# A decoder step's closing LayerNorm: tokens moved to the partitions before the statistics

## The chip, the core and the metric

The kernel runs on one core of one Trainium2 chip. The metric is device time in microseconds (us): the median of three runs. Each program is also run once under the hardware profiler; times inside a run are counted from the start of that profile's span. The engines are named as in the profile: PE (TensorE), PEld (its weight loads), DVE (VectorE), ACT (ScalarE), POOL (GpSimd) and SP (the engine that issues most DMAs).

## The reference

Two layers are applied to 1024 prompt tokens and 32 sample tokens (8 sequences of 4), model width 1024. Each layer ends with an MLP and a LayerNorm; the change touches the last of these LayerNorms alone, whose result is the output.

```python
x = _layer_norm(DN_ALPHA * x + mix, p['ln_mix_g'][i], p['ln_mix_b'][i])
hid = jnp.square(jax.nn.relu(x @ p['ffn_w1'][i]))
x = _layer_norm(DN_ALPHA * x + hid @ p['ffn_w2'][i], p['ln_ffn_g'][i], p['ln_ffn_b'][i])

def _layer_norm(x, g, b):                       # over the last axis, 1024 features
    mu = jnp.mean(xf, axis=-1, keepdims=True)
    var = jnp.mean(jnp.square(xf - mu), axis=-1, keepdims=True)
    y = (xf - mu) * lax.rsqrt(var + LN_EPS) * g + b
```

`y_prompt` is (1, 1024, 1024), `y_sample` is (8, 4, 1024), both float32.

## The kernel before

The residual stream lies transposed in SBUF: `X[128, 8, 1056]`, features on the 128 partitions in 8 tiles, the 1056 tokens along the free axis. The tokens are worked in three chunks of 352 columns (`ch[c]`, `CW` = 352). Each engine has its own instruction stream, written out by hand; semaphores with absolute counts order them.

The MLP runs in 8 blocks of 512 hidden features (`ffn_pe`, `ffn_act`, `ffn_dve`). In the last block (`last=True`) the second product goes chunk by chunk: 3 chunks x 4 units (`by_chunk(c, u)`), each unit two halves of 12 matmuls (a product split in three, by high and low parts of both operands). A half's 128x352 result lands in a PSUM bank: 6 and 7 for odd units, `2c` and `2c+1` for even ones. DVE adds each half to `X` (`add`, L1006); PE may start a unit only once the adds of the unit two before it are done (`F.acc`).

Between these units the closing LayerNorm `ln_f1` is woven in, with the features on the partitions (`ln_pe`, `ln_dve`, `ln_act`). For each chunk PE sums `X` over the partitions by matmuls with a block of ones (`group_sums`, 8 matmuls, which the trace shows as 16), ACT copies the partial sums out, PE sums them again and spreads the mean over all partitions, DVE subtracts it from 8 tiles (`ln_center`, L473), ACT squares them (`ln_square`), PE sums twice again (`ln_var_part`, `ln_var_sum`), ACT takes the root of the variance (`ln_sqrt`), DVE inverts it (`ln_inverse`, L491) and multiplies (`ln_scale`, L498), and ACT applies gain and bias, which lie on the partitions (`ln_affine`, L504).

Only then are the tokens turned to rows: `y_turn` transposes one block of 128 tokens (the ninth, `t = 8`, has 32) in 8 PE transposes into a pair of banks, ACT and DVE copy one bank each to `YR` (`y_left` L591, `y_right` L595), and SP sends the block out (L2182). Chunk 0 has its LayerNorm done while PE still multiplies; of chunk 1 the last parts and of chunk 2 the whole follow behind the last product, and 7 of the 9 turns behind these.

Of the kernel before, what the change touches and what calls it, by code (L numbers as in the profile page):

```python
# [46 lines left out]
def wait(eng, sem, val):  # L47

    if isinstance(val, int) and val <= 0:
        return  # L50
    eng.wait_ge(sem, val)


def program(nc, a, o):
    with ExitStack() as ctx:
# [198 lines left out]
        TR = at("TR", [P, 3, 2, CW], F32, O_T + 6 * CW * 4)  # L254
        HR = at("HR", [P, 4, TOK], F32, O_H + UNIT // 2)
        O_TE = O_T + 12 * CW * 4
        assert O_TE <= O_U + KT * CW * 4 - 1024
        QKP = at("QKP", [P, NJ, 4, 4], F32, O_TE)
        WKR = at("WKR", [P, NJ, 4, 4], F32, O_U + KT * CW * 4 + 2 * CW * 4)
# [192 lines left out]
        def ln_var_part(pe, L, c):  # L452
            pe.wait_ge(L.sq, L.b + c + 1)
            group_sums(pe, L, 2 * c + 1, lambda k: SQ[:, k])
# [33 lines left out]
        def ln_inverse(dve, L, c):  # L488
            dve.wait_ge(L.sd, L.b + c + 1)
            wait(dve, L.norm, L.b + c)  # L490
            dve.reciprocal(RST[:], SD[:]).then_inc(L.rst, 1)  # L491
# [54 lines left out]

        def ln_dve(dve, L, add, n, split=True):

            def low(c, *ms):
                for m in ms if split else ():  # L550
                    ln_low(dve, L, X, c, m)
            for c in range(3):
                add(c, 0)
                if c:
                    ln_center(dve, L, X, c - 1)
                if c == 2:
                    low(0, 0)
                for u in range(1, n):
                    if n == 4 and u == 2 and c == 2:
                        low(0, 1)  # L560
                    add(c, u)
                if c == 1 or n == 4 and c == 2:
                    ln_inverse(dve, L, c - 1)
                if c == 1:
                    ln_scale(dve, L, X, 0)
            if n == 2:
                low(0, 1)
            ln_center(dve, L, X, 2)
            if n == 2:
                ln_inverse(dve, L, 1)  # L570
            ln_scale(dve, L, X, 1)
            low(1, 0, 1)

        YBANK = (6, 0, 2)

        def y_rows(t):
            return slice(0, P if t < 8 else NDEC)

        def y_turn(pe, t):

            m = P if t < 8 else NDEC
            pe.wait_ge(ln_f1.y, ln_f1.y0 + 2 * ((t * P + m + CW - 1) // CW))
            wait(pe, e_y, t - 2)
            wait(pe, e_yb, t - 2)
            for k in range(KT):
                mm = pe.transpose(ps[0:m, YBANK[t % 3] + k // 4, (k % 4) * P:(k % 4 + 1) * P], X[:, k, t * P:t * P + m], ident[:])
            mm.then_inc(t_y, 1)

        def y_left(act, t):
            act.wait_ge(t_y, t + 1)  # L590
            act.copy(YR[y_rows(t), t, 0:512], ps[y_rows(t), YBANK[t % 3], :]).then_inc(e_y, 1)  # L591

        def y_right(dve, t):
            dve.wait_ge(t_y, t + 1)
            dve.tensor_copy(YR[y_rows(t), t, 512:1024], ps[y_rows(t), YBANK[t % 3] + 1, :]).then_inc(e_yb, 1)  # L595

        def ln_act(act, L, g, b, n, split=True):

            ln_part_out(act, L, 0, 0)
            ln_square(act, L, X, 0)  # L600
            ln_part_out(act, L, 0, 1)
            ln_sqrt(act, L, 0)
            ln_part_out(act, L, 1, 0)
            if n == 4:
                ln_affine(act, L, 0, 0, g, b, split)
                ln_affine(act, L, 0, 1, g, b, split)
                ln_square(act, L, X, 1)
                ln_part_out(act, L, 1, 1)
                ln_sqrt(act, L, 1)
                ln_part_out(act, L, 2, 0)  # L610
                ln_square(act, L, X, 2)
                for t in () if split else (0, 1):
                    y_left(act, t)
                ln_affine(act, L, 1, 0, g, b, split)
                ln_part_out(act, L, 2, 1)
                if not split:
                    ln_sqrt(act, L, 2)
                ln_affine(act, L, 1, 1, g, b, split)
            else:
                ln_affine(act, L, 0, 0, g, b, split)  # L620
                ln_square(act, L, X, 1)
                ln_affine(act, L, 0, 1, g, b, split)
                ln_part_out(act, L, 1, 1)
                ln_part_out(act, L, 2, 0)
                ln_sqrt(act, L, 1)
# [102 lines left out]
        def ffn_pe(pe, l, b, first, last, before=None):  # L728
# [49 lines left out]
            if last:  # L778
                def by_chunk(c, u, between):
                    i = 4 * c + u  # L780
                    if u == 0:
                        hidden_ready(c)
                    if i >= 2:
                        pe.wait_ge(F.acc, acc0 + 2 * (i - 1))
                    unit(c, u, i, lambda h: bank_of(c, u, h), between)
                ln_pe(pe, (ln_f0, ln_f1)[l], by_chunk, 4, F.acc, acc0)
                free_panels(pe, F.mm, mm0 + 36, 1)
                return
            if first:
# [146 lines left out]
        def ffn_dve(dve, l, b, first=False, last=False):  # L936
# [62 lines left out]
            if plain:  # L999
                def add(c, u):  # L1000
                    i = 4 * c + u if last else 3 * u + c
                    for h in range(2):
                        dve.wait_ge(F.mm, mm0 + 12 + 2 * i + h + 1)
                        x = X[:, 2 * u + h, ch[c]]
                        bank = bank_of(c, u, h) if last else 2 * c + h
                        dve.tensor_tensor(x, x, ps[:, bank, 0:CW], ALU.add).then_inc(F.acc, 1)  # L1006
                if first:
                    for u in range(4):
                        for c in range(3):
                            add(c, u)  # L1010
                    return
                ln_dve(dve, (ln_f0, ln_f1)[l], add, 4, split=(l == 0))
                return

            def add(g, name, h, c, bank, after=None):
# [1012 lines left out]
        def _(sp):  # L2028
# [146 lines left out]
            with sp.Fori(1, FB - 1) as b:  # L2175
                ffn_loads(sp, 1, b)
            ffn_loads(sp, 1, FB - 1, True)
            for t in range(9):
                sp.wait_ge(e_y, t + 1)
                sp.wait_ge(e_yb, t + 1)  # L2180
                dst = o["y_prompt"][0, t * P:(t + 1) * P] if t < 8 else o["y_sample"].rearrange("b t d -> (b t) d")
                sp.dma_start(dst, YR[y_rows(t), t]).then_inc(y_out, 16)  # L2182
            sp.wait_ge(y_out, 16 * 9)
# [9 lines left out]
        def _(pool):  # L2193
# [92 lines left out]
            with pool.Fori(1, FB - 1) as b:  # L2286
                ffn_splits(pool, 1, b)
            ffn_splits(pool, 1, FB - 1, True)


        @block.tensor
        def _(pe):
# [224 lines left out]
            with pe.Fori(1, FB - 1) as b:  # L2517
                ffn_pe(pe, 1, b, False, False)
            ffn_pe(pe, 1, FB - 1, False, True)
            y_turn(pe, 0)  # L2520
            y_turn(pe, 1)
            ln_var_part(pe, ln_f1, 2)
            ln_var_sum(pe, ln_f1, 2)
            pe.wait_ge(ln_f1.rst, ln_f1.b + 2)
            for t in range(2, 9):
                y_turn(pe, t)


# [1 line left out]
        def _(act):  # L2530
# [163 lines left out]
            with act.Fori(1, FB - 1) as b:  # L2694
                ffn_act(act, 1, b)
            ffn_act(act, 1, FB - 1, last=True)
            ln_act(act, ln_f1, R_FFNG + 1, R_FFNB + 1, 4, split=False)
            for m in range(2):
                ln_affine(act, ln_f1, 2, m, R_FFNG + 1, R_FFNB + 1, split=False)
            for t in range(2, 9):  # L2700
                y_left(act, t)


        @block.vector
        def _(dve):
# [260 lines left out]
            with dve.Fori(1, FB - 1) as b:  # L2966
                ffn_dve(dve, 1, b)
            ffn_dve(dve, 1, FB - 1, last=True)
            y_right(dve, 0)
            y_right(dve, 1)  # L2970
            ln_inverse(dve, ln_f1, 2)
            ln_scale(dve, ln_f1, X, 2)
            for t in range(2, 9):
                y_right(dve, t)


# [28 lines left out]
```

## Time and profile before

| | us |
|---|---|
| median of 3 runs | 3124.09 (3124.02 to 3124.42) |
| the profiled execution | 3122.82 |
| its span, first to last instruction | 3121.1 |
| PE busy in the span | 3010.2 (96%) |
| DVE busy | 1685.3 (54%) |
| ACT busy | 887.3 (28%) |
| POOL busy | 1064.5 (34%) |

The profiled execution is 1.27 us under the median, and 1.72 us of it lie outside the span. PE is busy nearly all through; the exception that matters here is the end of the span. Idle time of an engine that nobody waits for costs nothing, so the rows below are read for the chain of waits at the end, and for the cost of single instructions.

### The profile page before, as it was taken

The numbers are of one execution on the slowest core, as the hardware profiler recorded it, in microseconds if no ns is written. First come the engines' busy times: TensorE is split into PE (matmuls) and PEld (weight loads), VectorE is DVE, ScalarE is ACT, GpSimd is POOL, SyncE is SP. The second block draws the span as 40 slices with busy tenths as digits, with TensorE's granted clock in tenths as the row PEclk, the third lists the DMA queues.
The fourth block names the chain that finished last, engine by engine and source line by source line (L and its number), as shares of the span: only waits on it lengthen the run. The fifth ranks groups of instructions, "written<-read, shape, count | busy, mean of one in ns | idle before, by whom it ended". The sixth has DMA issues, their size and how long they took to land.

```text
span 3121.1 us, 51017 instructions
## 1 busy us (share of the span) xinstructions
PE 3010.2 (96%) x19736; PEld 2795.9 (90%) x19736; DVE 1685.3 (54%) x2558; ACT 887.3 (28%) x1571; POOL 1064.5 (34%) x739
## 2 busy tenths in 40 slices
PE   7998899999999999999989999999999999999997
PEld 7885789999999999999967878787998999999996
DVE  3877445544444455443358687878227344444445
ACT  4000542222222224111144444444006122222213
POOL 2232023555556432333201110112323355655540
PEclk9999999999999999999999999999999999999999
DMA  7555211111111113333255564747311111111111
GB/s 215 146 144 140 80 50 41 42 44 49 47 54 47 54 43 136 104 106 113 84 183 211 206 226 177 270 147 282 117 42 41 45 51 54 47 40 40 47 54 56
DMA packets 277974, 317.98 MB, mean 102 GB/s; under 512 B 25877, under 2 KB 217621, under 8 KB 276610
## 3 DMA queue, kind: packets, MB, share of 16 engines
q1 hardware_dynamic: 257577, 250.01, 25.9%
q10 hardware_dynamic: 12960, 40.04, 3.3%
q0 software_dynamic: 7296, 25.96, 2.4%
q8 instruction: 100, 1.64, 0.2%
q14 instruction: 41, 0.34, 0.0%
HBM read 224.63 MB, written 92.19 MB: 102 GB/s over the span
## 4 chain that ended last, share of the span: by engine, by line
PE 77%; DVE 10%; ACT 5%; issue 4%; DMA 1%; PEld 1%; POOL 0%; SPq 0%; ACTq 0%; DVEq 0%; another core or an unknown queue 0%; POOLq 0%; PEldq 0%
PE ps L421 19%; PE ps L422 18%; PE ps L423 18%; PE ps L806 3%; PE ps L805 3%; PE ps L807 3%; PE ps L2344 2%; PE ps L1396 2%; PE ps L1439 1%; DVE CB L2768 1%; DVE CT L1833 1%; PE ps L1405 1%; DVE RST L1997 1%; PE ps L1406 1%; PE ps L1407 1%
## 5 line engine op out<-in xcount | busy, mean ns | idle before, releaser
L421 PE MATMUL ps<-AH,WH 128*128 128x352 f32 x3072 | 999.4, 325 | 5.1 <-POOL WL L408 2.5
L423 PE MATMUL ps<-AH,WL 128*128 128x352 f32 x3072 | 985.6, 321 | 0.0
L422 PE MATMUL ps<-AL,WH 128*128 128x352 f32 x3072 | 985.6, 321 | 0.0
L421 PEld LDWEIGHTS ps<-AH,WH 128*128 128x128 f32 x3072 | 576.9, 188 | 30.6 <-issue 22.6
L422 PEld LDWEIGHTS ps<-AL,WH 128*128 128x128 f32 x3072 | 577.9, 188 | 1.1 <-issue 0.3
L423 PEld LDWEIGHTS ps<-AH,WL 128*128 128x128 f32 x3072 | 577.3, 188 | 0.0
L406 POOL TENSOR_SCALAR WH<-RAW 128x1024 fp32r<-128x1024 f32 x152 | 180.7, 1189 | 955.6 <-PEq L428 753.9
L408 POOL TENSOR_TENSOR WL<-RAW,WH 128x1024 fp32r<-128x1024 f32 x152 | 401.8, 2644 | 12.7
L1020 DVE TENSOR_TENSOR X<-X,ps 128x352 f32<-128x352 f32 x432 | 225.3, 521 | 264.4 <-PE ps L807 133.9
L920 ACT ACTIVATE SGF<-ps 128x352 f32<-128x352 f32 x192 | 88.9, 463 | 679.7 <-PE ps L423 679.6
L421 PE MATMUL ps<-HH,WH 128*128 128x352 f32 x768 | 250.6, 326 | 0.0
L981 DVE TENSOR_TENSOR HR<-SGF 128x352 f32<-128x352 f32 x144 | 92.8, 644 | 288.4 <-ACT SGF L920 286.5
L423 PE MATMUL ps<-HH,WL 128*128 128x352 f32 x768 | 246.3, 321 | 0.0
L422 PE MATMUL ps<-HL,WH 128*128 128x352 f32 x768 | 246.0, 320 | 0.0
L674 POOL TENSOR_TENSOR WL<-RAW,WH 128x1024 fp32r<-128x1024 f32 x48 | 117.2, 2441 | 182.1 <-ACT WH L700 181.1
L2768 DVE SCALAR_TENSOR_TENSOR CB<-U,PR,CB 128x32 f32<-128x32 f32 (+3 forms) x180 | 156.8, 931 | 0.7
L421 PEld LDWEIGHTS ps<-HH,WH 128*128 128x128 f32 x768 | 144.1, 188 | 5.4 <-issue 4.6
L422 PEld LDWEIGHTS ps<-HL,WH 128*128 128x128 f32 x768 | 144.3, 188 | 0.8
L423 PEld LDWEIGHTS ps<-HH,WL 128*128 128x128 f32 x768 | 144.0, 187 | 0.0
L1439 PE MATMUL ps<-QT,XCH 128*128 128x256 f32 (+1 forms) x640 | 137.0, 358 | 0.0
L690 POOL TENSOR_TENSOR WL<-RAW,WH 128x1024 fp32r<-128x1024 f32 x48 | 117.0, 2437 | 44.9 <-ACT WH L703 43.9
L1439 PEld LDWEIGHTS ps<-QT,XCH 128*128 128x128 f32 x640 | 112.9, 190 | 13.8
(349 smaller groups left out, 5121.4 us busy)
## 6 DMA issues: line engine op xcount, KB each, us to landing
RAW<-in_ffn_w SPq DMA_DIRECT2D x128, 512.0 KB, 3.8
CT<-in_state_mlstm_C SPq DMA_DIRECT2D x32, 1024.0 KB, 5.5
out_C_s<-CT SPq DMA_DIRECT2D x32, 1024.0 KB, 6.0
RAW<-in_ml_w_in SPq DMA_DIRECT2D x32, 512.0 KB, 4.0
RAW<-in_conv_w_pw SPq DMA_DIRECT2D x24, 512.0 KB, 8.3
STK<-u_scratch SPq DMA_DIRECT2D x64, 184.0 KB, 3.9
xc_scratch<-XC ACTq DMA_DIRECT2D x16, 528.0 KB, 2.7
so_scratch<-SO ACTq DMA_DIRECT2D x16, 528.0 KB, 3.7
```

The lines of the kernel that those rows point to most:

```text
L406: pool.tensor_scalar(WH[:, k % 4], RAW[:, k % 2], 1.0, 0.0, ALU.mult, ALU.add).then_inc(w_hi, 1)
L408: pool.tensor_tensor(WL[:, k % 4], RAW[:, k % 2], WH[:, k % 4].bitcast(F32), ALU.subtract).then_inc(w_split, 1)
L421: pe.matmul(ps[:, bank, 0:CW], wh[:, k, cols], hi[:, k, cs], start=(k == 0), stop=False)
L422: pe.matmul(ps[:, bank, 0:CW], wh[:, k, cols], lo[:, k, cs], start=False, stop=False)
L423: mm = pe.matmul(ps[:, bank, 0:CW], wl[:, k, cols], hi[:, k, cs], start=False, stop=(k == nk - 1))
L674: pool.tensor_tensor(WL[:, 2 * g % 4], raw, WH[:, 2 * g % 4].bitcast(F32), ALU.subtract).then_inc(w_split, 1)
L690: pool.tensor_tensor(WL[:, (2 * g + 1) % 4], raw, WH[:, (2 * g + 1) % 4].bitcast(F32), ALU.subtract).then_inc(w_split, 1)
L805: pe.matmul(ps[:, bank, 0:CW], wh, hi(k), start=(start and k == 0), stop=False, skip_group_check=True)
L806: pe.matmul(ps[:, bank, 0:CW], wh, lo(k), start=False, stop=False, skip_group_check=True)
L1020: dve.tensor_tensor(x, x, ps[:, bank, 0:CW], ALU.add).then_inc(F.acc, 1)
L1439: mm = pe.matmul(ps[:, 3 + q % 2, o_:256], xch(h)[:, dt, i * P:(i + 1) * P], QT[:, dt, tc * 256 + o_:tc * 256 + 256], start=(dt == 0), sto ...
L2768: ins = dve.scalar_tensor_tensor(y, x(t), w, y, ALU.mult, ALU.add)
```

## The change

Each block of tokens is turned first, as soon as its chunk's sums are complete, and the LayerNorm is done on rows: tokens on the partitions, features along the free axis.

- `GB` holds gain and bias as rows, spread over all partitions by two DMAs of 512 KB behind the last block's weight loads on SP; DVE waits for them before the first `add` of the last block.
- PE turns blocks 0 to 4 inside units (1,1), (1,3), (2,1), (2,2), (2,3), between their two halves; blocks 5 to 8 behind the last unit. All statistics matmuls of `ln_f1` go.
- DVE, per block: two `bn_stats` of 512 columns from PSUM and a `bn_aggr` (`y_stats`), then (x - mean) * gain from PSUM to `YR` (`y_gain`, a `scalar_tensor_tensor` of 1024 columns) and a reciprocal of one column.
- ACT, per block: a `Sqrt` of one column (`y_root`). For blocks 0 to 6 ACT also scales the row by the reciprocal (`y_scale`) and POOL adds the bias (`y_bias`).
- For blocks 7 and 8 DVE does the last two steps in one instruction (`y_end`).

```diff
+        GB = at("GB", [P, 2, D_MODEL], F32, O_U)
...
-        YBANK = (6, 0, 2)
+        YBANK = (0, 0, 0, 2, 0, 2, 4, 6, 0)
+        YPREV = {1: 0, 2: 1, 4: 2, 5: 3, 8: 4}
+        YTURN = {(1, 1): 0, (1, 3): 1, (2, 1): 2, (2, 2): 3, (2, 3): 4}
+        YSHARED = range(7)
...
         def y_turn(pe, t):
-            pe.wait_ge(ln_f1.y, ln_f1.y0 + 2 * ((t * P + m + CW - 1) // CW))
-            wait(pe, e_y, t - 2)
-            wait(pe, e_yb, t - 2)
+            chunks = (t * P + m + CW - 1) // CW
+            pe.wait_ge(ff[1].acc, ff[1].nacc + block_base(FB - 1, 24, 36) + 8 * chunks)
+            if t in YPREV:
+                pe.wait_ge(ln_f1.cent, ln_f1.b + YPREV[t] + 1)
...
+        def y_stats(dve, t):
+            r = y_rows(t)
             dve.wait_ge(t_y, t + 1)
+            for h in range(2):
+                ins = dve.bn_stats(BS[r, t % 2, h], ps[r, YBANK[t] + h, :])
+            ins.then_inc(ln_f1.norm, 1)
+            dve.wait_ge(ln_f1.norm, ln_f1.b + t + 1)
+            dve.bn_aggr(MV[r, t], BS[r, t % 2].rearrange("p h s -> p (h s)")).then_inc(ln_f1.var, 1)
+
+        def y_gain(dve, t):
+            r = y_rows(t)
+            dve.wait_ge(ln_f1.var, ln_f1.b + t + 1)
+            dve.scalar_tensor_tensor(y_out_row(t), y_pair(t), MV[r, t, 0:1], gain_row(0, t), ALU.subtract, ALU.mult).then_inc(ln_f1.cent, 1)
+            dve.wait_ge(ln_f1.sd, ln_f1.b + t + 1)
+            dve.reciprocal(RSD[r, t:t + 1], SDT[r, t:t + 1]).then_inc(ln_f1.rst, 1)
+
+        def y_end(dve, t):
+            r = y_rows(t)
+            dve.wait_ge(ln_f1.rst, ln_f1.b + t + 1)
+            dve.wait_ge(ln_f1.cent, ln_f1.b + t + 1)
+            dve.scalar_tensor_tensor(YR[r, t], YR[r, t], RSD[r, t:t + 1], GB[r, 1], ALU.mult, ALU.add).then_inc(e_yb, 1)
+
+        def y_root(act, t):
+            r = y_rows(t)
+            act.wait_ge(ln_f1.var, ln_f1.b + t + 1)
+            act.activation(SDT[r, t:t + 1], MV[r, t, 1:2], ACT.Sqrt, bias=eps[r]).then_inc(ln_f1.sd, 1)
+
+        def y_scale(act, t):
+            r = y_rows(t)
+            act.wait_ge(ln_f1.rst, ln_f1.b + t + 1)
+            act.wait_ge(ln_f1.cent, ln_f1.b + t + 1)
+            act.activation(YR[r, t], YR[r, t], ACT.Copy, scale=RSD[r, t:t + 1]).then_inc(ln_f1.y, 1)
+
+        def y_bias(pool, t):
+            r = y_rows(t)
+            pool.wait_ge(ln_f1.y, ln_f1.y0 + t + 1)
+            pool.tensor_tensor(YR[r, t], YR[r, t], GB[r, 1], ALU.add).then_inc(e_y, 1)
...
# the last block, PE
-                ln_pe(pe, (ln_f0, ln_f1)[l], by_chunk, 4, F.acc, acc0)
+                    for c in range(3):
+                        for u in range(4):
+                            by_chunk(c, u, turned)
# the last block, DVE
-                ln_dve(dve, (ln_f0, ln_f1)[l], add, 4, split=(l == 0))
+                dve.wait_ge(s_rows, 16 * 20)
+                for c in range(3):
+                    for u in range(4):
+                        add(c, u)
+                        if (c, u) in YTURN:
+                            y_stats(dve, YTURN[c, u])
+                            y_gain(dve, YTURN[c, u])
# SP
             ffn_loads(sp, 1, FB - 1, True)
+            sp.wait_ge(ff[1].mm, ff[1].nmm + block_base(FB - 1, 36, 48))
+            for n, name in enumerate(("ln_ffn_g", "ln_ffn_b")):
+                sp.dma_start(GB[:, n], a[name][1:2].to_broadcast([P, D_MODEL])).then_inc(s_rows, 16)
             for t in range(9):
-                sp.wait_ge(e_y, t + 1)
-                sp.wait_ge(e_yb, t + 1)
+                if t in YSHARED:
+                    sp.wait_ge(e_y, t + 1)
+                else:
+                    sp.wait_ge(e_yb, t - len(YSHARED) + 1)
# behind the last block: POOL, PE, ACT, DVE
+            for t in YSHARED:
+                y_bias(pool, t)
...
+            for t in range(5, 9):
                 y_turn(pe, t)
...
+            for t in range(9):
+                y_root(act, t)
+                if t in YSHARED:
+                    y_scale(act, t)
...
+            for t in range(5, 8):
+                y_stats(dve, t)
+                y_gain(dve, t)
+            y_stats(dve, 8)
+            y_end(dve, 7)
+            y_gain(dve, 8)
+            y_end(dve, 8)
```

The removed lines behind the last block are the calls of `ln_act`, `ln_affine`, `ln_var_part`, `ln_var_sum`, `ln_inverse`, `ln_scale`, `y_left` and `y_right`.

## Rows read from the trace of the kernel before

**Rows 1.** Busy time by stretch: stretch, length, busy us (instructions) per engine, granted PE clock.

```profile
3032.70:3087.10 54.40, 54.35 (x361) 48.73 (x359) 26.50 (x31) 13.70 (x18) 7.30 (x4) 1.00 0.00 1
3087.10:3117.20 30.10, 16.65 (x108) 12.27 (x108) 20.24 (x17) 17.87 (x29) 0.00 (x0) 0.77 0.26 106
```

**Rows 2.** The chain of waits, its end: start, us, what.

```profile
3087.09 0.53 DVE X L1006
...
3087.66 1.44 PE ps L442 x16
...
3106.04 4.70 ACT X L504 x8
...
3111.29 5.12 PE ps L586 x32
...
3116.43 0.68 DVE YR L595
```

**Rows 3.** PE's instructions in order of time, last block: start, us, instruction, count.

```profile
3032.66 0.32 PE L421 MATMUL ps<-HH,WH 128*128 128x352 f32 x1
...
3033.14 0.32 PE L421 MATMUL ps<-HH,WH 128*128 128x352 f32 x1
...
3081.05 1.39 PE L442 MATMUL ps<-SQ,ones_g 128*32 128x352 f32 x16
...
3090.32 1.91 PE L586 MATMUL ps<-ident,X 128*128 128x128 f32 x16
```

**Rows 4.** DVE's groups by line and shape: busy us, mean ns, idle before.

```profile
L595 DVE COPY YR<-ps 128x512 f32<-128x512 f32 x8 | 5.3, 687 | 4.8 <-PE ps L586 4.8
L1725 DVE TENSOR_SCALAR BT<-BT,RT 128x1 f32<-128x1 f32 x4 | 0.9, 214 | 0.1
L1992 DVE TENSOR_TENSOR HT<-HT,ps 128x1024 f32<-128x1024 f32 x16 | 19.4, 1214 | 0.0
L1833 DVE SCALAR_TENSOR_TENSOR CT<-CT,ROWB,ps 128x512 f32<-128x512 f32 x128 | 93.6, 732 | 0.2 <-PE ps L1499 0.2
L2768 DVE SCALAR_TENSOR_TENSOR CB<-U,PR,CB 128x1024 f32<-128x1024 f32 x70 | 94.3, 1347 | 0.0
L491 DVE RECIPROCAL RST<-SD 128x352 f32<-128x352 f32 x12 | 28.2, 2347 | 16.1 <-ACT SD L483 16.1
L1997 DVE RECIPROCAL RST<-SD 128x32 f32<-128x32 f32 x4 | 1.4, 343 | 0.0
```

**Rows 5.** The groups of ACT and POOL that come nearest to the new steps.

```profile
L703 ACT CAST WH<-RAW 128x1024 fp32r<-128x1024 f32 x36 | 37.8, 1049 | 210.0 <-POOL RAW L682 210.0
L1580 ACT ACTIVATE SD<-ps,tiny 128x32 f32<-128x32 f32 x4 | 1.2, 288 | 0.0
L674 POOL TENSOR_TENSOR WL<-RAW,WH 128x1024 fp32r<-128x1024 f32 x48 | 117.2, 2441 | 182.1 <-ACT WH L700 181.1
```

**Rows 6.** SP's issues in order of time: start, us, line, count.

```profile
2990.75 27.39 SPq L398 DMA_DIRECT2D RAW<-in_ffn_w  x4
...
3117.21 0.58 SPq L2182 DMA_DIRECT2D out_y_sample<-YR  x1
```

**Rows 7.** DMA issues of the page: the weight loads, KB each, us to landing.

```profile
RAW<-in_ffn_w SPq DMA_DIRECT2D x128, 512.0 KB, 3.8
```

**Rows 8.** POOL and DVE in order of time, early in the span.

```profile
57.91 2.39 POOL L408 TENSOR_TENSOR WL<-RAW,WH 128x1024 fp32r<-128x1024 f32 x1
...
59.00 0.58 DVE L2792 SCALAR_TENSOR_TENSOR U<-ps,PR,SG 128x352 f32<-128x352 f32 x1 [5.82 <-ACT SG L2572]
```

**Rows 9.** POOL and DVE in order of time, just ahead of the last block's second product.

```profile
3011.26 2.55 POOL L408 TENSOR_TENSOR WL<-RAW,WH 128x1024 fp32r<-128x1024 f32 x1
...
3011.65 2.54 DVE L978 TENSOR_TENSOR HL<-SQF,HH 128x352 fp32r<-128x352 f32 x1
```

**Rows 10.** The line of ACT's root: min/median/max ns, first and last start.

```profile
L483 ACT ACTIVATE SD<-ps,eps x15: 537/555/557, 322.6 to 3101.4; 128x352 f32<-128x352 f32 x15
L483 ACT ACT_TABLE_LOAD  x4: 1283/1283/1283, 318.5 to 424.0; - x4
```

More of the change, by code:

```diff
@@ L256, in program @@
         O_TE = O_T + 12 * CW * 4
+        GB = at("GB", [P, 2, D_MODEL], F32, O_U)
+        BS = at("BS", [P, 2, 2, 6], F32, O_U + 8192)
+        MV = at("MV", [P, 9, 2], F32, O_U + 8192 + 128)
+        SDT = at("SDT", [P, 9], F32, O_U + 8192 + 256)
+        RSD = at("RSD", [P, 9], F32, O_U + 8192 + 320)
         assert O_TE <= O_U + KT * CW * 4 - 1024
@@ L572, in ln_dve, with y_pair, y_out_row @@
             low(1, 0, 1)
-        YBANK = (6, 0, 2)
+        YBANK = (0, 0, 0, 2, 0, 2, 4, 6, 0)
+        YPREV = {1: 0, 2: 1, 4: 2, 5: 3, 8: 4}
+        YTURN = {(1, 1): 0, (1, 3): 1, (2, 1): 2, (2, 2): 3, (2, 3): 4}
+        YSHARED = range(7)
         def y_rows(t):
             return slice(0, P if t < 8 else NDEC)
+        def y_pair(t):
+            return ps[y_rows(t), YBANK[t]:YBANK[t] + 2, :]
+        def y_out_row(t):
+            return YR[y_rows(t), t].rearrange("p (b k) -> p b k", b=2)
@@ L579, in y_turn, with gain_row @@
+        def gain_row(n, t):
+            return GB[y_rows(t), n].rearrange("p (b k) -> p b k", b=2)
         def y_turn(pe, t):
             m = P if t < 8 else NDEC
-            pe.wait_ge(ln_f1.y, ln_f1.y0 + 2 * ((t * P + m + CW - 1) // CW))
-            wait(pe, e_y, t - 2)
-            wait(pe, e_yb, t - 2)
+            chunks = (t * P + m + CW - 1) // CW
+            pe.wait_ge(ff[1].acc, ff[1].nacc + block_base(FB - 1, 24, 36) + 8 * chunks)
+            if t in YPREV:
+                pe.wait_ge(ln_f1.cent, ln_f1.b + YPREV[t] + 1)
@@ L585, in y_turn @@
             for k in range(KT):
-                mm = pe.transpose(ps[0:m, YBANK[t % 3] + k // 4, (k % 4) * P:(k % 4 + 1) * P], X[:, k, t * P:t * P + m], ident[:])
+                mm = pe.transpose(ps[0:m, YBANK[t] + k // 4, (k % 4) * P:(k % 4 + 1) * P], X[:, k, t * P:t * P + m], ident[:])
             mm.then_inc(t_y, 1)
[L589 to L593, printed above, removed]
+        def y_stats(dve, t):
+            r = y_rows(t)
@@ L611, in ln_act @@
                 ln_square(act, L, X, 2)
-                for t in () if split else (0, 1):
-                    y_left(act, t)
                 ln_affine(act, L, 1, 0, g, b, split)
@@ L785, in by_chunk, with turned @@
                     unit(c, u, i, lambda h: bank_of(c, u, h), between)
-                ln_pe(pe, (ln_f0, ln_f1)[l], by_chunk, 4, F.acc, acc0)
+                if l == 0:
+                    ln_pe(pe, ln_f0, by_chunk, 4, F.acc, acc0)
+                else:
+                    def turned(c, u):
+                        if (c, u) in YTURN:
+                            y_turn(pe, YTURN[c, u])
+                    for c in range(3):
+                        for u in range(4):
+                            by_chunk(c, u, turned)
                 free_panels(pe, F.mm, mm0 + 36, 1)
@@ L1011, in ffn_dve @@
                     return
-                ln_dve(dve, (ln_f0, ln_f1)[l], add, 4, split=(l == 0))
+                if l == 0:
+                    ln_dve(dve, ln_f0, add, 4)
+                    return
+                dve.wait_ge(s_rows, 16 * 20)
+                for c in range(3):
+                    for u in range(4):
+                        add(c, u)
+                        if (c, u) in YTURN:
+                            y_stats(dve, YTURN[c, u])
+                            y_gain(dve, YTURN[c, u])
                 return
@@ L2177, in _ @@
             ffn_loads(sp, 1, FB - 1, True)
+            sp.wait_ge(ff[1].mm, ff[1].nmm + block_base(FB - 1, 36, 48))
+            for n, name in enumerate(("ln_ffn_g", "ln_ffn_b")):
+                sp.dma_start(GB[:, n], a[name][1:2].to_broadcast([P, D_MODEL])).then_inc(s_rows, 16)
             for t in range(9):
-                sp.wait_ge(e_y, t + 1)
-                sp.wait_ge(e_yb, t + 1)
+                if t in YSHARED:
+                    sp.wait_ge(e_y, t + 1)
+                else:
+                    sp.wait_ge(e_yb, t - len(YSHARED) + 1)
                 dst = o["y_prompt"][0, t * P:(t + 1) * P] if t < 8 else o["y_sample"].rearrange("b t d -> (b t) d")
@@ L2519, in _ @@
             ffn_pe(pe, 1, FB - 1, False, True)
[L2520 to L2525, printed above, removed]
+            for t in range(5, 9):
                 y_turn(pe, t)
@@ L2696, in _ @@
             ffn_act(act, 1, FB - 1, last=True)
[L2697 to L2701, printed above, removed]
+            for t in range(9):
+                y_root(act, t)
+                if t in YSHARED:
+                    y_scale(act, t)
         @block.vector
@@ L2968, in _ @@
             ffn_dve(dve, 1, FB - 1, last=True)
[L2969 to L2974, printed above, removed]
+            for t in range(5, 8):
[5 more added lines that the diff above has]
+            y_end(dve, 8)
 _INS = ["x_prompt", "x_sample", "state_conv", "state_mlstm_conv", "state_mlstm_C", "state_mlstm_n", "state_mlstm_m",
```

1 line of the change is left out of this document (removed).

## The prediction

> **What bounds the kernel now.** The busy times by stretch come first: until 3087.1 us PE works without a gap at the full clock (54.35 of 54.40 us), so until there only PE's own work counts. In the 30 us behind it no engine is busy for more than 20 [rows 1]: a chain that hands over from engine to engine. The chain of waits then shows which: the last `add` on DVE (ends 3087.62), the sums of chunk 2 on PE, then DVE and ACT in turn, the eight gain-and-bias instructions on ACT (4.70 us), the four last turns on PE (5.12), and the last copy, which ends at 3117.11 [rows 2]. From there to the end of the span (3121.1) the last output takes 4.0 us, its issue included. So the part at stake is 29.5 us of serial chain (3087.62 to 3117.11), plus what the statistics cost in PE's stream before it.
>
> **PE's stream.** The second product has 288 matmuls, of which three start in 0.48 us [rows 3]: 46.1 us, from 3032.66 to 3078.7. It really ends at 3087.06, so the woven-in sums cost 8.3 us (one group is 1.39). All go. In their place come five turns. Two turns took 1.91 us [rows 3], so one is 0.96; what PE loses at each break between product and turn has no row of its own, and I bound it by 0 and 0.5 and take 0.25. Five turns are 6.0 us, the product ends at 3084.7, and the last `add` at 3085.3: a gain of 2.3.
>
> No wait holds PE in between. Turns need a chunk's adds (0.6 us behind the product) and a bank that DVE has left. DVE needs about 3.1 us for a block (below) and 1.04 for a unit's two adds; a unit with a turn lasts 3.84 + 1.2 = 5.0 us on PE, so DVE is through before the next unit ends. This holds until a block costs DVE some 4.0 us.
>
> **A block on DVE.** `bn_stats` is nowhere in the trace. The nearest row is the copy of the same 512 columns from PSUM, 0.687 us [rows 4]; below it lies the bare slope between 512 and 1024 columns, 1.03 ns each or 0.53 us, above it I allow 1.0. I take 0.69, twice 1.37, since both read one PSUM bank. `bn_aggr` reads 12 numbers: the nearest is 0.214 for one column [rows 4]; 0.1 to 0.5, I take 0.21. `y_gain`: a sum of 1024 columns with PSUM is 1.214, and the form with a per-partition scalar adds 0.045 (0.732 against 0.687 at 512): 1.26. The reciprocal costs 6.26 ns a column between 32 and 352 columns (343 and 2347 ns [rows 4]), so one column is 0.15; before, each chunk paid 2.35. Three waits on DVE's own results take some 0.04 each. Together D = 3.1.
>
> Beside it, per block: the root on ACT (0.29 [rows 5]) lies under the 1.26 of `y_gain`, so DVE's wait for it costs nothing; without this cover it would cost 0.3 a block. ACT's scaling, 1.05 for the plain 1024 columns [rows 5] and some 0.1 for the pointer, must end before the next root, which is wanted 1.6 us later. POOL's add takes 2.44 [rows 5], less than D, so neither falls behind.
>
> **The new end.** At 3085.3 DVE has blocks 4 to 8 left: 5 D = 15.5, and two `y_end` of about 1.3 (1.35 for the like, some of them held up [rows 4]): 18.1 in place of 29.5. The turns of blocks 5 to 8 lie under block 4 and later ones. The last `y_end` ends at 3103.4, and with 4.0 for the output the span is 3107.4: 13.7 less. Block 6 takes the other way: `y_gain` ends at 3094.3, reciprocal and scaling at 3095.7, POOL at 3098.2, its output near 3102: 5 us in hand.
>
> **The added waits.** All DVE adds of the last block wait for `GB`, and PE behind them from its third unit. The last weight load is issued at 3018 (2990.75 + 27.39 [rows 6]), behind it the two loads of 512 KB, which land 3.8 us after an issue [rows 7]: about 3026 if one follows the other, 11 before the first add at 3037. Hidden; cover gone, each us late would cost one. Behind SP's waits only outputs are queued, in order.
>
> **POOL beside DVE.** The trace shows both sides. A DVE instruction with one PSUM and one SBUF operand and a scalar, the very form of `y_gain`, ran 0.58 us wholly inside a POOL add of 2.39, and neither is longer than elsewhere [rows 8]. A DVE instruction with two SBUF operands of 352 columns took 2.54 in place of 0.53 while POOL added [rows 9]. Of the new ones only `y_end` is of that kind: at 3099.3, 1.1 us behind POOL's last end. If POOL is late, it costs up to 2 us.
> The Trainium skill speaks against sharing these steps: "Perfetto Trace Analysis", section Optimizing Scalar/DVE Operations, says that work moved between VectorE and GpSimd might not help, as they share an SBUF read port; "SBUF — State Buffer", section Who interferes with whom, narrows that to VectorE instructions with two SBUF inputs or in a two-port mode. By the first the sum would be the first rival's below, by the second my own; the rows agree with the second.
>
> **Rivals.**
> (1) POOL holds up `y_gain` too. For: it has an SBUF operand and an SBUF scalar; against: [rows 8]. Block t-1's bias starts 1.25 us behind its reciprocal and lasts until 3.7; block t's `y_gain` wants to start at 1.55: 2.15 lost in blocks 5, 6 and 7, and 0.2 in block 4: 3117.
> (2) Slower than before: `bn_stats` takes several passes over a column, as the reciprocal does. At 6.26 ns a column it is 3.35 us, D = 8.4, the end 26.5 longer; and DVE, at 9.4 for a unit with a turn, holds PE back in units (2,1) to (2,3) by some 12: 3149. It decides at 1.8 us per `bn_stats` (D = 5.3): up to D = 4 each us costs 5, beyond it 7, and 13.7 are used up. Against it: nothing but the reciprocal in the trace runs so slowly.
> (3) ACT's table changes between root and scaling. Each load is 1.28 us, but 15 roots stand beside 4 loads, the last at 424 us, with copies and squares between the later ones [rows 10]. With two loads a block ACT's round is 2.56 + 0.29 + 1.14 + 0.15 = 4.1, one more than D, in four blocks: 3114.5.
> (4) The change doesn't do what it says, since the end moves to POOL's way: it would need an add of over 3.8 us there instead of 2.44, block after block: 3112 to 3118.
>
> **How the numbers follow.** The sum is made against the profiled execution, 3122.82: 3109.1 by it. Against the median of the runs, 3124.09, it is 3110.4, my forecast, with chance 0.82; rival 1 has 0.06, rival 2 0.05, rival 3 0.03, rival 4 0.04. The lower ends (0.53 for `bn_stats`, 0.1 for the aggregate, no breaks) take off 1.6, 0.6 and 1.3, and not all come together: 3107. The upper ends (1.0, 0.5, breaks of 0.5) add 3.1, 1.5 and 1.3: 3116.3; rivals 3 and, nearly, 1 lie in or at that. Range 3106.5 to 3117. A measurement here can tell 0.2%, 6.2 us: under 3117.8 counts as faster. The forecast, rival 3, half of 1 and some of 4 less the unlikely ends give 0.88; same 0.06, slower 0.06.
>
> **What would show it.** In the profile after: no group sums in the last block, the last product matmul near 3084.7; `bn_stats` near 0.69 each; DVE without gaps from 3085 to 3103; roots under `y_gain`; `y_gain` of 1.26 also under POOL's adds; the last output issued near 3103.5. Wrong if `bn_stats` is over 1 us, if DVE waits for ACT in each block, if `y_gain` stretches beside POOL, if the adds start behind 3037, or if PE shows gaps in the last units.

## The result, and the profile after

The changed kernel took 3102.42 us (median of four runs, 3102.2 to 3104.41) against 3124.06 before: a ratio of 0.9938, 95% interval 0.9922 to 0.9954. Forecast were 3110.4 and a range of 3106.5 to 3117. The sign and the mechanism (DVE's row-wise work sets the end) were right; the gain, 21.6 us, is 1.6 times the 13.7 forecast.

First the two traces. Of the changed kernel, page 1 and DVE's work behind the last add (start, us, instruction, count); line numbers have moved on by the added lines (L612 and L615 are `y_stats`, L620 and L622 `y_gain`, L628 `y_end`, L1061 the `add`):

```profile
span 3099.8 us, 50797 instructions
...
PE 2991.6 (97%) x19628; PEld 2788.3 (90%) x19628; DVE 1682.2 (54%) x2584; ACT 867.4 (28%) x1542; POOL 1081.6 (35%) x746
```
```profile
3034.43 0.94 DVE L1061 TENSOR_TENSOR X<-X,ps 128x352 f32<-128x352 f32 x2
...
3080.50 0.52 DVE L1061 TENSOR_TENSOR X<-X,ps 128x352 f32<-128x352 f32 x1 [0.93 <-PE ps L428]
3080.94 1.29 DVE L612 BATCH_NORM_STATS2 BS<-ps 128x6 f32<-128x512 f32 x2
3082.26 0.21 DVE L615 BATCH_NORM_AGGREGATE MV<-BS 128x2 f32<-128x12 f32 x1
3082.51 1.28 DVE L620 SCALAR_TENSOR_TENSOR YR<-ps,MV,GB 128x1024 f32<-128x1024 f32 x1
3083.71 0.15 DVE L622 RECIPROCAL RSD<-SDT 128x1 f32<-128x1 f32 x1
3083.78 1.28 DVE L612 BATCH_NORM_STATS2 BS<-ps 128x6 f32<-128x512 f32 x2
...
3093.68 1.24 DVE L628 SCALAR_TENSOR_TENSOR YR<-YR,RSD,GB 128x1024 f32<-128x1024 f32 x1
3094.84 1.27 DVE L620 SCALAR_TENSOR_TENSOR YR<-ps,MV,GB 32x1024 f32<-32x1024 f32 x1
3096.03 0.14 DVE L622 RECIPROCAL RSD<-SDT 32x1 f32<-32x1 f32 x1
3096.21 1.27 DVE L628 SCALAR_TENSOR_TENSOR YR<-YR,RSD,GB 32x1024 f32<-32x1024 f32 x1
```

DVE goes from the last add (ends 3081.02) to the last `y_end` (3097.48) without a gap of over 0.05 us, where the old chain of [rows 2] wandered through three engines. A block takes 2.84 us (3080.94 to 3083.78). Busy times by stretch, in the columns of [rows 1], confirm it: behind the last add DVE is busy 16.11 of 16.46 us, and PE, whose four last turns were a link of the old chain, 3.87.

```profile
3034.43:3081.02 46.59, 46.03 (x302) 45.65 (x300) 23.07 (x46) 5.79 (x8) 11.16 (x6) 1.00 0.09 35
3081.02:3097.48 16.46, 3.87 (x32) 3.30 (x32) 16.11 (x28) 4.92 (x8) 8.78 (x4) 0.68 0.39 159
```

PE's own rows show a turn between two halves of a unit, where [rows 3] had the group sums:

```profile
3050.92 0.32 PE L428 MATMUL ps<-HH,WL 128*128 128x352 f32 x1
3051.08 1.03 PE L604 MATMUL ps<-ident,X 128*128 128x128 f32 x8
3051.87 0.41 PE L426 MATMUL ps<-HH,WH 128*128 128x352 f32 x1
3052.12 0.32 PE L427 MATMUL ps<-HL,WH 128*128 128x352 f32 x1
```

The adds of the two halves stand 2.78 us apart; the gap ahead of the second is 2.26, where without a turn it is 1.39:

```profile
3051.28 0.52 DVE L1061 TENSOR_TENSOR X<-X,ps 128x352 f32<-128x352 f32 x1 [1.39 <-PE ps L428]
3054.06 0.52 DVE L1061 TENSOR_TENSOR X<-X,ps 128x352 f32<-128x352 f32 x1 [2.26 <-PE ps L428]
```

One thing in the pair of traces does not belong to the change: the first add of the last block is at 3034.43 in place of 3037.00, although the two loads of `GB`, issued at 3015.60 and 3016.15, are all that the change adds ahead of it. So the table below splits the end of each trace into three parts that leave that out: from the start of the first add of the last block to the end of its last add, from there to the end of DVE's last instruction, and from there to the end of the span (all read from DVE's rows in order of time, and the span). The repeats show how steady the sum is.

| kernel | first add at | to the last add's end | DVE behind it | to the end | sum |
|---|---|---|---|---|---|
| before | 3037.00 | 50.6 | 29.5 | 4.0 | 84.1 |
| before, second trace | 3038.02 | 50.6 | 28.1 | 5.5 | 84.2 |
| changed | 3034.43 | 46.6 | 16.5 | 2.3 | 65.4 |
| changed, second trace | 3036.06 | 46.6 | 16.5 | 2.4 | 65.4 |
| changed, third trace | 3037.73 | 46.6 | 16.5 | 2.3 | 65.4 |
| forecast | 3037.00 | 48.3 | 18.1 | 4.0 | 70.4 |

The change is worth 18.7 us (84.1 less 65.4): 4.0 in PE's stream, 13.0 on DVE, 1.7 at the output. The last two go by the first trace of the kernel before; by its second trace the same sum divides into 11.6 and 3.1, for a reason that the experiments show below. The forecast had 13.7, and is short by about 1.7 in each of the three parts. The other 2.6 of the first pair lie ahead of the changed code.

### The profile page after: what moved, and what is told of

It is laid out like the page before. It is cut to its first block, busy times and chain, and to the rows that moved or that the text cites. A ratio compares the mean times of both kernels' runs of the same rounds, so it can differ in the third digit from the quotient of the medians.

```text
span 3099.8 us, 50797 instructions
## 1 busy us (share of the span) xinstructions
PE 2991.6 (97%) x19628; PEld 2788.3 (90%) x19628; DVE 1682.2 (54%) x2584; ACT 867.4 (28%) x1542; POOL 1081.6 (35%) x746
## 4 chain that ended last, share of the span: by engine, by line
PE 78%; DVE 11%; ACT 5%; issue 4%; PEld 1%; DMA 1%; POOL 0%; SPq 0%; ACTq 0%; DVEq 0%; another core or an unknown queue 0%; POOLq 0%; PEldq 0%
PE ps L426 19%; PE ps L427 18%; PE ps L428 18%; PE ps L861 3%; PE ps L860 3%; PE ps L862 3%; PE ps L2415 2%; PE ps L1460 2%; PE ps L1503 1%; DVE CB L2833 1%; DVE CT L1897 1%; PE ps L1469 1%; DVE RST L2061 1%; PE ps L1470 1%; PE ps L1471 1%
```

## The experiments

**The two kernels again.** No edit.

> The kernel before, unchanged, for a second trace. In the first pair of traces the changed kernel reached the first add of the last block 2.6 us earlier (3034.43 against 3037.00), although no line ahead of it differs. Theory (chance): the place of that difference is near 313 us, where the granted PE clock was 0.66 in one trace and 1.00 in the other, and it falls either way in any kernel: this trace has its first add anywhere from 3034 to 3038, runs from 3119.5 to 3124.5, but 84.1 us from the first add to the end of the span, as in the first trace. Rival (the change moved it): the kernel before always has the slow place, first add at 3037.0, and about 3124.

> The changed kernel, unchanged. Theory (chance upstream): 65.4 us from the first add of the last block to the end of the span, and a first add from 3034 to 3038, so 3102 to 3105. Rival (the change moved what is ahead): first add always at 3034.4, runs at 3102.3 within 0.3.

> The changed kernel once more, on the same chip as the next one and with five rounds. Theory (what lies ahead of the last block varies by chance by some 8 us from run to run): 65.4 us from the first add of the last block to the end, its first add anywhere from 3034 to 3043, and runs between 3100 and 3109. Rival (the changed kernel is the faster one ahead of its last block too): first adds at 3034 to 3036 and a median near 3102.4.

Measured: the first add of the last block at 3038.02 in the kernel before, at 3036.06 and 3037.73 in the changed one; the sums of the table. Ten runs of the kernel before went from 3119.52 to 3125.55, thirteen of the changed one, all told, from 3100.97 to 3106.55; both reach a little beyond what was expected. In the fourteen traces of this study, all of kernels that are the same up to the last block but for the loads of `GB`, the first add lies between 3034.43 and 3042.42, for the changed kernel three times between 3034 and 3038. So what lies ahead of the last block varies by itself, and in the first pair it fell the changed kernel's way. One place where it happens can be seen; PE's rows at 313 us, in the kernel before and in the changed one, the same 32 matmuls:

```profile
313.06 2.58 PE L442 MATMUL ps<-SQ,ones_g 128*32 128x352 f32 x16 [3.35 <-ACT SQ L478]
315.40 2.57 PE L442 MATMUL ps<-CB,ones_g 128*32 128x352 f32 x16
```
```profile
313.70 1.39 PE L447 MATMUL ps<-SQ,ones_g 128*32 128x352 f32 x16 [3.34 <-ACT SQ L483]
314.91 1.37 PE L447 MATMUL ps<-CB,ones_g 128*32 128x352 f32 x16
```

In the first the granted clock was 0.66 from 310 to 320 us, and 0.50, the lower of its two levels (1.2 GHz), while these matmuls ran; in the second it was 1.00 (2.4 GHz). The second trace of the kernel before has 1.39 and 1.37 there too, so it is no property of either kernel. That trace lost about 4 us in another place, between 104 and 182 us, where the granted clock was 1.00 in both traces of the kernel before: the clock is not the only thing that varies. Against the rival also speaks the third trace of the changed kernel, with its first add at 3037.73. Why a run falls one way or the other was not tried. The mean of the 13 runs of the changed kernel is 3103.2, that of all 46 runs of the kernel before 3122.6: 19.4 apart, which the 18.7 of the traces nearly covers; that the kernels also differ by the 0.7 left ahead of the last block is not excluded. So the experiments below are compared by the parts of their traces (five of them were run once only); the last add's end, DVE behind it and the time to the end are given in the order of the table.

**Earlier turns.**

```diff
-        YBANK = (0, 0, 0, 2, 0, 2, 4, 6, 0)
-        YPREV = {1: 0, 2: 1, 4: 2, 5: 3, 8: 4}
-        YTURN = {(1, 1): 0, (1, 3): 1, (2, 1): 2, (2, 2): 3, (2, 3): 4}
+        YBANK = (0, 0, 2, 0, 2, 0, 4, 6, 2)
+        YPREV = {1: 0, 3: 1, 4: 2, 5: 3, 8: 4}
+        YTURN = {(1, 1): 0, (1, 3): 1, (2, 0): 2, (2, 1): 3, (2, 2): 4}
```

> Blocks 2, 3 and 4 are turned one unit earlier: in (2,0), (2,1), (2,2), so that VectorE's work on block 4 lies beside the last unit's matmuls. Theory (behind the last product VectorE alone sets the end, 2.84 us a block): 2.8 us less than the changed kernel, last add to the end of the span 16.0 in place of 18.8. Rival (the end hangs on GpSimd's adds or on the outputs): less than 1 us less. Second rival (a turn one unit earlier makes PE wait for a bank): the last add comes later than 46.1 us behind the first one.

Measured: 46.7, 14.9, 2.4: sum 64.0, 1.4 less and not 2.8. Neither rival holds: PE lost nothing, and the outputs still follow in 2.4. DVE's rows show where the rest went: with block 4 gone from behind the last add, DVE stands still there until PE has turned block 5.

```profile
3087.97 1.10 DVE L1061 TENSOR_TENSOR X<-X,ps 128x352 f32<-128x352 f32 x2
3090.26 1.30 DVE L612 BATCH_NORM_STATS2 BS<-ps 128x6 f32<-128x512 f32 x2 [1.18 <-PE ps L604]
```

In the changed kernel block 4 was the cover of that turn. 2.84 less a gap of 1.18 is 1.66; the tail shrank by 1.55. The runs (median of four 3102.63, from 3100.74 to 3108.27) are too far apart to show it.

**The half turn.** On top of the earlier turns:

```diff
+        def y_turn_half(pe, g):
+            if g == 0:
+                pe.wait_ge(ff[1].acc, ff[1].nacc + block_base(FB - 1, 24, 36) + 20)
+                pe.wait_ge(ln_f1.cent, ln_f1.b + 4)
...
+            for k in range(4 * g, 4 * g + 4):
+                mm = pe.transpose(ps[0:P, YBANK[5] + g, (k % 4) * P:(k % 4 + 1) * P], X[:, k, 5 * P:6 * P], ident[:])
+            mm.then_inc((ln_f1.part, t_y)[g], 1)
...
# PE, unit (2, 3), between its halves
+                            y_turn_half(pe, 0)
# DVE, behind block 4, ahead of the last unit's adds
+            dve.bn_stats(BS[:, 1, 0], ps[:, YBANK[5], :])
...
# behind the last unit: PE turns the other half; one statistics instruction is left of block 5
-            for t in range(5, 9):
+            y_turn_half(pe, 1)
+            for t in range(6, 9):
                 y_turn(pe, t)
...
-            for h in range(2):
+            for h in (1,) if t == 5 else range(2):
```

> The kernel with earlier turns, and the first four feature tiles of block 5, complete by then, are turned and read by one statistics instruction inside the last unit. In the run with earlier turns VectorE stood still 1.18 us behind the last add, until PE had turned block 5. Theory (that gap is what ate the rest of the 2.84 us): the gap falls to 0.75 and one instruction of 0.65 is gone from behind it, while the last add comes up to 0.3 later: 0.6 to 1.1 less than the 64.0 from the first add to the end, so about 63.1, and 3100 to 3103 by the runs. Rival (the end does not hang on this gap): 64.0.

Measured: 47.1, 13.9, 2.3: sum 63.3, 0.7 less. The last add came 0.4 later (up to 0.3 was expected), and the gap is 0.75 in the trace, as expected:

```profile
3087.66 0.70 DVE L627 BATCH_NORM_STATS2 BS<-ps 128x6 f32<-128x512 f32 x1 [0.75 <-PE ps L615]
```

Of the 1.04 us by which the part behind the last add shrank, 0.43 are the gap and 0.60 the instruction that went from behind it: the end does hang on both. The five runs (3097.76 to 3104.89, median 3103.10) do not tell this from the run with earlier turns.

**All turns behind the last product.**

```diff
-        YBANK = (0, 0, 0, 2, 0, 2, 4, 6, 0)
+        YBANK = (0, 2, 4, 6, 0, 2, 4, 6, 0)
-        YPREV = {1: 0, 2: 1, 4: 2, 5: 3, 8: 4}
+        YPREV = {4: 0, 5: 1, 6: 2, 7: 3, 8: 4}
-        YTURN = {(1, 1): 0, (1, 3): 1, (2, 1): 2, (2, 2): 3, (2, 3): 4}
+        YTURN = {}
...
-            chunks = (t * P + m + CW - 1) // CW
+            chunks = 3
...
-            for t in range(5, 9):
+            for t in range(9):
                 y_turn(pe, t)
...
-            for t in range(5, 8):
+            for t in range(8):
                 y_stats(dve, t)
                 y_gain(dve, t)
```

> All nine turns behind the last product, nothing of the closing normalisation woven into it; the row-wise steps and their sharing stay. Measured from the first add of the last block to the end of the span (65.4 us in the changed kernel, 84.1 before). Theory (the gain of the rows comes from VectorE's work on blocks 0 to 3 lying beside the matmuls): PE is rid of five turns of 0.87, so the last add ends 42.2 behind the first in place of 46.6; VectorE then waits about 1.2 for the first turn, has 8 blocks of 2.83 in place of 4, and the end is 73.5: 8.1 more. Rival (the row-wise steps by themselves are the gain, with or without cover): within 3 us of 65.4.

Measured: 42.2, 29.0, 2.4: sum 73.5, to the tenth what the theory had; the rival of "within 3 us" falls. The row-wise form is thus worth 10.6 of the 18.7 us even without any cover (84.1 to 73.5), and laying four blocks beside the matmuls another 8.1. DVE's first row behind the last add has the wait that the theory put at 1.2:

```profile
3084.41 1.29 DVE L612 BATCH_NORM_STATS2 BS<-ps 128x6 f32<-128x512 f32 x2 [1.19 <-PE ps L604]
```

The parts say where the two savings lie. Of the 10.6, 8.4 are ahead of the last add's end (50.6 to 42.2): PE's stream is rid of the statistics, which the prediction had put at 8.3. Behind it the nine blocks take 29.0, hardly less than the 29.5 of the old chain, and 1.6 are at the output. So the row-wise work by itself is not shorter behind the last product: nearly all of the 13 us that the changed kernel saves there come from the four blocks done beside the matmuls, paid for with 4.4 us of turns in PE's stream.

**No sharing.**

```diff
-        YSHARED = range(7)
+        YSHARED = ()
...
 # DVE, blocks 0 to 4, then 5 and 6
                             y_gain(dve, YTURN[c, u])
+                            y_end(dve, YTURN[c, u])
...
                 y_gain(dve, t)
+                if t < 7:
+                    y_end(dve, t)
```

> VectorE does the last step of every block (scale and bias in one instruction); ScalarE does the roots alone, GpSimd nothing. Theory (VectorE's chain sets the end, and the sharing takes 1.24 us of each block off it): three more such steps behind the last add, for blocks 4 to 6, 3.7 us more: 69.1 from the first add to the end, with the last add where it was. Rival (sharing costs as much as it saves, since GpSimd's adds hold up VectorE): within 0.7 of 65.4.

Measured: 47.2, 20.5, 2.3: sum 70.0, 4.6 more. Of these 4.0 are the three `y_end` and their waits; 0.6 are the last add, which came later, since DVE then has 5.0 us of work in a unit with a turn, against 4.7 of PE (2.78 and 1.91 between its adds): in the last two units DVE's rows have no gap any more ahead of the adds.

```profile
3076.97 1.29 DVE L628 SCALAR_TENSOR_TENSOR YR<-YR,RSD,GB 128x1024 f32<-128x1024 f32 x1
3078.17 0.95 DVE L1061 TENSOR_TENSOR X<-X,ps 128x352 f32<-128x352 f32 x2
3079.03 1.29 DVE L612 BATCH_NORM_STATS2 BS<-ps 128x6 f32<-128x512 f32 x2
```

So here work moved from VectorE to ScalarE and GpSimd did help, by 4.6 us. The Trainium skill ("Perfetto Trace Analysis", Optimizing Scalar/DVE Operations) has a caution that moving it between VectorE and GpSimd might not help, as they share an SBUF read port. In this trace the instructions left on VectorE beside GpSimd's adds take only one operand from SBUF (beside a scalar per partition), and `y_gain` is no longer there than elsewhere: it has 1.28 here, where GpSimd does nothing, and 1.28 under the adds of the changed kernel, as of block 5 under the add of block 4:

```profile
3085.12 2.34 POOL L644 TENSOR_TENSOR YR<-YR,GB 128x1024 f32<-128x1024 f32 x1 [2.35 <-ACT YR L639]
```
```profile
3085.34 1.28 DVE L620 SCALAR_TENSOR_TENSOR YR<-ps,MV,GB 128x1024 f32<-128x1024 f32 x1
```

**Block 7 shared too.**

```diff
-        YSHARED = range(7)
+        YSHARED = range(8)
...
             y_stats(dve, 8)
-            y_end(dve, 7)
             y_gain(dve, 8)
```

> ScalarE and GpSimd also finish block 7, so VectorE has one instruction of 1.24 us less in its chain, but its last one, on block 8, with two operands in SBUF, now falls in GpSimd's add of block 7. Theory (a GpSimd add and a VectorE instruction with two SBUF operands exclude each other): the last VectorE instruction, free to start 1.24 us earlier, starts only as GpSimd's add ends, about 1 us later, and takes about 2.2 in the trace in place of 1.27: the end 0.1 to 0.4 us earlier, 65.1. Rival (no such exclusion for these operands): 1.2 less, 64.2.

Measured: sum 65.0, 0.4 less, not 1.2. GpSimd's add of block 7 and DVE's last instruction, in order of time:

```profile
3097.57 2.34 POOL L644 TENSOR_TENSOR YR<-YR,GB 128x1024 f32<-128x1024 f32 x1 [0.48 <-ACT YR L639]
```
```profile
3097.75 1.27 DVE L620 SCALAR_TENSOR_TENSOR YR<-ps,MV,GB 32x1024 f32<-32x1024 f32 x1
3098.95 0.14 DVE L622 RECIPROCAL RSD<-SDT 32x1 f32<-32x1 f32 x1
3099.13 1.85 DVE L628 SCALAR_TENSOR_TENSOR YR<-YR,RSD,GB 32x1024 f32<-32x1024 f32 x1
```

`y_gain` (L620), with one PSUM and one SBUF operand, runs its usual 1.27 under the add; `y_end` (L628), with two in SBUF, takes 1.85 and ends 1.07 behind the add's end at 3099.91. [rows 8] and [rows 9] showed both forms before. The Trainium skill ("SBUF — State Buffer", Who interferes with whom) says that the first form does not contend with GpSimd and the second does; the trace agrees in kind.

**The statistics twice.**

```diff
+        BX = at("BX", [P, 2, 6], F32, O_U + 8192 + 384)
...
+            for h in range(2 if t >= 5 else 0):
+                dve.bn_stats(BX[r, h], ps[r, YBANK[t] + h, :])
             for h in range(2):
                 ins = dve.bn_stats(BS[r, t % 2, h], ps[r, YBANK[t] + h, :])
```

> The two statistics instructions of blocks 5 to 8 are done twice, the first time into a tile that nobody reads. Theory (each microsecond on VectorE behind the last add is one of the time): 4 times 1.24 to 1.29, 5.0 us more from the first add of the last block to the end: 70.4. Rival (ScalarE, GpSimd or the outputs carry part of the end): less than 3 us more.

Measured: 46.6, 21.2, 2.4: sum 70.2, 4.8 more, for eight instructions of 0.68 that add 0.60 each to the chain, since each starts a little before the one ahead ends. The 5.0 of the theory added up lengths. What DVE does behind the last add is paid in full.

**Outputs held back.**

```diff
             for t in range(9):
+                if t == 5:
+                    sp.wait_ge(e_yb, 2)
                 if t in YSHARED:
                     sp.wait_ge(e_y, t + 1)
```

> The outputs of blocks 5, 6 and 7 (512 KB each) are held back until block 8 is done, so that four outputs are issued in a row at the end, as before the change. Theory (in the kernel before the last output waited behind others that filled the DMA engines): 1664 KB at the 420 GB/s of the old tail take 4.0 us, with about 1.9 to land some 6 us from the last VectorE instruction to the end of the span in place of 2.3: 3.6 us more. Rival (an output's landing is a fixed time): three more issues of 0.33 us each: 1.0 us more.

Measured: 46.6, 16.5, 6.05: sum 69.1, 3.7 more, as the theory of the queue had it. Behind DVE's last instruction (ends 3101.55) the DMA engines fill up (the last two columns are their share and GB/s):

```profile
3104.00:3106.00 2.00, 0.00 (x0) 0.00 (x0) 0.00 (x0) 0.00 (x0) 0.00 (x0) 0.50 1.01 416
```

The time from the last instruction to the end is no fixed price of an output; it depends on what is in the DMA engines ahead of it.

**The kernel before, with earlier outputs.** DVE copies both banks of blocks 2 to 4.

```diff
+        def y_left_dve(dve, t):
+            dve.wait_ge(t_y, t + 1)
+            dve.tensor_copy(YR[y_rows(t), t, 0:512], ps[y_rows(t), YBANK[t % 3], :]).then_inc(e_y, 1)
...
-            for t in range(2, 9):
+            act.wait_ge(e_y, 5)
+            for t in range(5, 9):
                 y_left(act, t)
...
             for t in range(2, 9):
+                if t < 5:
+                    y_left_dve(dve, t)
                 y_right(dve, t)
```

> The kernel before, with one difference: VectorE copies both banks of blocks 2, 3 and 4, so that their outputs need not wait until ScalarE is through with gain and bias of chunk 2. Theory (in the kernel before the outputs of seven blocks, issued from 3111 us on, filled the DMA engines until the end of the span, and so set it): with three of them gone by then the end comes 2.4 to 3.5 us behind the last copy in place of 4.0 and 5.5, and 81 to 83 us behind the first add in place of 84.1. Rival (an output needs 4 us from its copy, whatever else is under way): 4.0 or more behind the last copy.

Measured: 50.6, 29.2, 3.3: sum 83.1, 1.0 less, a tenth above the range expected. The last copy came 0.3 sooner than in the first trace and 1.1 later than in the second, but its output took 3.3 in place of 4.0 and 5.5. It says the same as the two traces of the kernel before, by stretch at their end, first and second trace, in the same columns:

```profile
3112.00:3114.00 2.00, 2.00 (x11) 2.00 (x10) 0.69 (x1) 0.74 (x2) 0.00 (x0) 0.50 1.01 414
...
3116.00:3118.00 2.00, 0.39 (x4) 0.10 (x1) 0.93 (x2) 0.72 (x2) 0.00 (x0) 1.00 1.00 410
3118.00:3120.00 2.00, 0.00 (x0) 0.00 (x0) 0.00 (x0) 0.00 (x0) 0.00 (x0) 1.00 1.02 401
```
```profile
3112.00:3114.00 2.00, 1.67 (x16) 1.70 (x17) 0.57 (x1) 1.76 (x4) 0.00 (x0) 1.00 0.47 195
...
3116.00:3118.00 2.00, 0.01 (x1) 0.00 (x0) 0.68 (x1) 0.57 (x1) 0.00 (x0) 1.00 1.02 420
3118.00:3120.00 2.00, 0.00 (x0) 0.00 (x0) 0.00 (x0) 0.00 (x0) 0.00 (x0) 0.55 1.03 420
```

In both the DMA engines are full from 3112 or 3113 us until about a microsecond before the end, though the second trace has its last copies 1.4 us sooner behind its adds (its last four turns, behind a wait of 1.56, took 3.69 at a granted clock of 1.00; those of the first trace, behind a wait of 2.64, took 5.10 at 0.72, partly at the lower level). Its sum is the same, 84.2. The outputs of blocks 2 to 8, held until ACT was through with gain and bias of chunk 2, set the end in the kernel before, not the last copy. ACT's rows of the first trace show the order:

```profile
3106.04 4.69 ACT L504 ACTIVATE X<-X,PR 128x352 f32<-128x352 f32 x8 [1.80 <-DVE X L498]
3110.63 1.52 ACT L591 COPY YR<-ps 128x512 f32<-128x512 f32 x3
```

The outputs behind these copies are 3.28 MB (six blocks of 512 KB and one of 128); at 415 GB/s they take 7.9 us, and the engines are full for some 8. The nine outputs of that trace were underway for very different times:

```profile
DMA to landing us min/median/max: 2.6/3.5/4.1
```

In the changed kernel the outputs no longer set the end. Share and rate behind 3094 us:

```profile
3094.00:3096.00 2.00, 0.00 (x0) 0.00 (x0) 2.00 (x2) 0.08 (x1) 0.00 (x0) 0.50 0.74 305
3096.00:3098.00 2.00, 0.00 (x0) 0.00 (x0) 1.44 (x3) 0.00 (x0) 0.00 (x0) 0.50 0.51 209
```

**All savings together.** Earlier turns, half turn, block 7 shared.

> Earlier turns, the half turn of block 5 in the last unit, and ScalarE and GpSimd finishing block 7. Theory (the savings behind the last add sum up): 63.26 less the 0.43 that sharing block 7 gave by itself: 62.8 from the first add to the end, 2.6 less than the changed kernel, and a median of the runs lower by 1 to 4. Rival (the shared GpSimd add then holds up the last VectorE instruction for longer): 63.3 or more.

Measured: 47.1, 13.4, 2.4: sum 62.9, 2.5 less than the changed kernel, as summed up. The runs don't show it, and the median lower by 1 to 4 did not come: 3103.24 (median of five, 3097.59 to 3105.48) against 3101.82 of the changed kernel on the same chip (3100.97 to 3105.6); what lies ahead of the last block varies by more than the gain. By the traces it is the best version of the last block; that it is a faster kernel is not shown.

## Why the forecast's size was wrong

- **What bounds the end [rows 1, 2].** Right as to the chain up to ACT's gain and bias, wrong behind it: the four turns and the last copy did not set the end, the outputs did (the second trace has the last copy 1.4 us sooner and the same sum). "The last output takes 4.0 us" was taken for a price that stays; it was a queue. Seven blocks went out in a row at 400 to 420 GB/s, and the spread of the landing times (2.6 to 4.1 us in the kernel before) could have raised the question. In the changed kernel a block leaves every 2.8 us, and the last output is there 2.3 us behind its last instruction: 1.7 us too many in the sum.
- **PE's stream.** The five turns were put at 1.2 us each, of which 0.25 for breaks; they take 0.87 each (two adds are 2.78 apart with a turn between, 1.91 without). In the rows above a turn is 0.79 from start to start (3051.08 to 3051.87), and the matmul behind it delays the next by 0.09 (0.25 in place of 0.16): the break cost 0.09, not 0.25, and the pair's 1.91 in [rows 3], a length, was 0.17 too long for each turn. This is 1.65 of the 1.7 us by which the last add came sooner than forecast. The 8.3 for the statistics were right (8.4 with all turns behind).
- **No wait holds PE.** Right: 46.6 in each of the three traces, and the last add still waits 0.93 for PE. The bound given, about 4 us a block, was near the truth too: with 4.1 (no sharing) the last add came 0.6 later.
- **A block on DVE.** `bn_stats` 0.684 (forecast 0.69), the aggregate 0.209 (0.21), `y_gain` 1.284 (1.26), the reciprocal 0.154 (0.15): every price by the nearest row was right to 3%. The sum was not: 3.1 against 2.84. Added up were lengths, but in these rows an instruction that isn't held by a wait starts some 0.07 before the one ahead of it ends (`y_gain` at 3082.51 for 1.28, the reciprocal at 3083.71). Five blocks and two `y_end` made 1.6 us of it: 16.5 in place of 18.1.
- **ACT and POOL beside DVE.** Right: roots of 0.29 under `y_gain`, scalings of 1.15, adds of 2.34 to 2.39; POOL's last one ended 0.6 us before `y_end` of block 7 began.
- **The added waits.** Right: the two loads of `GB` were issued 18 us before the first add, which starts as the instruction ahead of it ends.
- **The rivals.** POOL never held up `y_gain` (1.28 under its adds and 1.28 without); `bn_stats` costs what a copy costs, not what the reciprocal does; no table load came between root and scaling; the end is DVE's (the statistics done twice cost all of what they took).
- **The range.** Its ends were built from the unknown prices, and these were the best known part. What was taken as known, the output, the breaks and the adding up of lengths, all erred the same way, by 5.0 us together. The 2.6 us by which the first pair's start differed, in code that is the same, were not in the range at all, and that they fell the changed kernel's way was luck. The forecast of the median missed by 8.0: these 5.0 and 2.6, and 0.4 by which the median lies nearer to the span than before. The range is missed without the luck too: the mean of the 13 runs is 3103.2, 3.3 below its lower end. As to the spread, three runs within 0.4 us had looked like a kernel that repeats itself, ten runs of the same file spread over 6.

## What to carry to other kernels

Look at the share of the DMA engines before you read the time from the last instruction to the end as a latency: if they are full, the outputs are the bound, and what matters is when the first of them may go. A chain on one engine is summed from start to start in rows that follow each other, not from lengths; a step that takes cover from another one must be priced with its cover gone (the turn of block 5 ate 1.18 of the 2.84 us won). Sharing with ScalarE and GpSimd paid in full here while the instructions left on VectorE beside it took one operand from PSUM; with the first that took both from SBUF it paid 0.4 of 1.2 us.

## What the runs showed of the hardware

- `BATCH_NORM_STATS2` on 512 float32 columns from PSUM took 684 ns, as long as a copy of them (687); on 32 partitions 668.
- A DVE instruction with two SBUF operands that started 1.56 us into a GpSimd add of 2.34 was not held for its whole length behind the add: it took 1.85 and ended 1.07 behind the add, 0.2 less than its own 1.27.
- The same 32 matmuls at the same place of the program took 4.9 us at a granted clock of 0.50 (1.2 GHz) in one execution and 2.6 at 1.00 (2.4 GHz) in another, with 3.35 and 3.34 us of waiting just ahead of them.
